# A rewritten last normalization, with gates on TensorE, and a wide rank count in the expert route

### Which function is being tuned?

```python
def hierarchical_moe(h, w_group, b_group, w_expert, b_expert, w_gate, w_up, w_down):
    pg = softmax(h @ w_group + b_group)              # 4 groups, top 1
    g_prob, g_idx = lax.top_k(pg, 1)
    le = (h @ w_expert + b_expert).reshape(N, N_GROUPS, EXPERTS_PER_GROUP)[arange(N), g_idx[:, 0]]
    e_prob, e_local = lax.top_k(softmax(le), TOP_K)  # 2 of the 8 experts of that group
    gates = g_prob * e_prob / e_prob.sum(-1, keepdims=True)
    # tokens sorted by expert into blocks of 128 rows: place = start of the expert + rank of the token in it
    ...
    ys = lax.map(expert_block, (xs, block_expert)).reshape(n_rows, D)
    ys = ys * row_gate[:, None]
    out = zeros((N + 1, D)).at[row_tok].add(ys)[:N]

x = layer_norm(DEEPNORM_ALPHA * x + (1 + g2) * y, ln_g, ln_b)    # the last one is the output
```

### What was edited?

In `route`, loops over the 8 tiles become single operations over all tiles; `both` is made from the two one-hot choices ahead of `oh`; a running sum over tiles, `upto`, is made on VectorE; and TensorE computes `rank` with two wide matmuls and `total` with one, in place of 36 and 8 narrow ones. `route` runs three times.

`residual_norm` is replaced by `last_norm`, unrolled over the 8 tiles. The two gated expert rows are added on TensorE by matmuls with diagonal matrices of the gates; sums and sums of squares come from ScalarE; all loads have buffers of their own; all gathers are issued by GpSimd in a row, and the stores are issued by SyncE. Lines of `last_norm` that are alike in the old function appear as context.

```diff
-def residual_norm(nc, name, x, mod, part, ln_g, ln_b, alpha, x_out, *, y=None, experts=None, nxt=None, by_columns=False):
...
+def last_norm(nc, name, x, mod, part, ln_g, ln_b, alpha, x_out, experts, ident_dram):
+    HALF, DEEP = D // 2, 4
     with Stage(nc, name) as st:
+        ident, each = st.sb("ident", [P, P]), st.sb("each", [P, 2, TILES, P])
         gate, g, b = (st.sb(n, [P, D]) for n in ("gate", "g", "b"))
+        xt, first, second = (st.sb(n, [P, TILES, D]) for n in ("xt", "first", "second"))
+        z, o, spare = st.sb("z", [P, DEEP, D]), st.sb("o", [P, DEEP, D]), st.sb("spare", [P, 2, D])
+        places, gates = st.sb("places", [P, 2, TILES], U32), st.sb("gates", [P, 2, TILES])
+        total, mean, square, inv, rstd = (st.sb(n, [P, TILES]) for n in ("total", "mean", "square", "inv", "rstd"))
+        y = [st.ps(f"y{j}", [P, D]) for j in range(DEEP)]
+        p_in, e_in, gate_in, c_in = (st.sem(n) for n in ("p_in", "e_in", "gate_in", "c_in"))
+        x_in, y_in, o_st = ([st.sem(f"{n}{t}") for t in range(TILES)] for n in ("x_in", "y_in", "o_st"))
+        scaled, one_added, y_done, gated, z_done, summed, mean_done = (
+            st.sem(n) for n in ("scaled", "one_added", "y_done", "gated", "z_done", "summed", "mean_done"))
+        squared, eps_added, inv_done, root_done, centred, o_done = (
+            st.sem(n) for n in ("squared", "eps_added", "inv_done", "root_done", "centred", "o_done"))
         with st.block() as block:
             @block.sync
             def _(sp):
+                sp.dma_start(places[:, :, :], experts[1]).then_inc(p_in, 16)
+                sp.dma_start(ident[:, :], ident_dram).then_inc(e_in, 16)
+                sp.dma_start(gates[:, :, :], experts[2]).then_inc(e_in, 16)
+                for t in range(TILES):
+                    sp.dma_start(xt[:, t], x[t * P:(t + 1) * P, :]).then_inc(x_in[t], 16)
+                for t in range(TILES):
+                    sp.wait_ge(o_done, t + 1)
+                    sp.dma_start(x_out[t * P:(t + 1) * P, :], o[:, t % DEEP]).then_inc(o_st[t], 16)
+                for t in range(TILES):
+                    sp.wait_ge(o_st[t], 16)
+            @block.gpsimd
+            def _(pool):
+                pool.wait_ge(p_in, 16)
+                for t in range(TILES):
+                    for k, dst in enumerate((first, second)):
+                        pool.indirect_dma_start(out=dst[:, t], out_offset=None, in_=experts[0],
+                                                in_offset=bass.IndirectOffsetOnAxis(ap=places[:, k, t:t + 1], axis=0)).then_inc(y_in[t], 16)
+            @block.tensor
+            def _(pe):
+                pe.wait_ge(scaled, 1)
+                for t in range(TILES):
+                    if t >= DEEP:
+                        pe.wait_ge(gated, t - DEEP + 1)
+                    pe.wait_ge(y_in[t], 32)
+                    for n in range(2):
+                        for k, src in enumerate((first, second)):
+                            last = pe.matmul(y[t % DEEP][:, n * HALF:(n + 1) * HALF], each[:, k, t], src[:, t, n * HALF:(n + 1) * HALF],
+                                             start=k == 0, stop=k == 1)
+                    last.then_inc(y_done, 1)
+            @block.scalar
+            def _(act):
+                act.dma_start(gate[:, :], mod[0, part * D:(part + 1) * D].partition_broadcast(P)).then_inc(gate_in, 16)
+                for dst, src in ((g, ln_g), (b, ln_b)):
+                    act.dma_start(dst[:, :], src.partition_broadcast(P)).then_inc(c_in, 16)
+                def add_up(t):
+                    act.wait_ge(z_done, t + 1)
+                    if t > 0:
+                        act.wait_ge(summed, t)
+                    act.activation(spare[:, 0], z[:, t % DEEP], ACT.Copy, accum_out=total[:, t:t + 1]).then_inc(summed, 1)
+                def spread(t):
+                    act.wait_ge(mean_done, t + 1)
+                    if t > 0:
+                        act.wait_ge(squared, t)
+                    act.activation(spare[:, 1], z[:, t % DEEP], ACT.Square, bias=mean[:, t:t + 1], accum_out=square[:, t:t + 1]).then_inc(squared, 1)
+                def root(t):
+                    act.wait_ge(inv_done, t + 1)
+                    act.activation(rstd[:, t:t + 1], inv[:, t:t + 1], ACT.Sqrt).then_inc(root_done, 1)
+                for t in range(TILES + 2):
+                    if t >= 2:
+                        root(t - 2)
+                    if t < TILES:
+                        add_up(t)
+                    if 1 <= t <= TILES:
+                        spread(t - 1)
             @block.vector
             def _(dve):
+                def combine(t):
+                    j = t % DEEP
+                    dve.wait_ge(y_done, t + 1)
+                    if t >= DEEP:
+                        dve.wait_ge(squared, t - DEEP + 1)
+                    dve.tensor_tensor(z[:, j], y[j][:, :], gate[:, :], ALU.mult).then_inc(gated, 1)
+                    dve.wait_ge(x_in[t], 16)
+                    dve.wait_ge(gated, t + 1)
+                    dve.scalar_tensor_tensor(z[:, j], xt[:, t], alpha, z[:, j], ALU.mult, ALU.add).then_inc(z_done, 1)
+                def centre(t):
+                    dve.wait_ge(summed, t + 1)
+                    dve.tensor_scalar(mean[:, t:t + 1], total[:, t:t + 1], -1.0 / D, None, ALU.mult).then_inc(mean_done, 1)
+                def inverse(t):
+                    dve.wait_ge(squared, t + 1)
+                    dve.tensor_scalar(inv[:, t:t + 1], square[:, t:t + 1], 1.0 / D, LN_EPS, ALU.mult, ALU.add).then_inc(eps_added, 1)
+                    dve.wait_ge(eps_added, t + 1)
+                    dve.reciprocal(inv[:, t:t + 1], inv[:, t:t + 1]).then_inc(inv_done, 1)
+                def normed(t):
+                    j = t % DEEP
+                    if t >= DEEP:
+                        dve.wait_ge(o_st[t - DEEP], 16)
+                    dve.scalar_tensor_tensor(o[:, j], z[:, j], mean[:, t:t + 1], g[:, :], ALU.add, ALU.mult).then_inc(centred, 1)
+                    dve.wait_ge(root_done, t + 1)
+                    dve.wait_ge(centred, t + 1)
+                    dve.scalar_tensor_tensor(o[:, j], o[:, j], rstd[:, t:t + 1], b[:, :], ALU.mult, ALU.add).then_inc(o_done, 1)
+                dve.wait_ge(e_in, 32)
+                dve.tensor_tensor(each[:, :, :, :].rearrange("p k t q -> p (k t) q"), ident[:, :].unsqueeze(1).to_broadcast([P, 2 * TILES, P]),
+                                  gates[:, :, :].rearrange("p k t -> p (k t)").unsqueeze(2).to_broadcast([P, 2 * TILES, P]), ALU.mult).then_inc(scaled, 1)
+                dve.wait_ge(gate_in, 16)
+                dve.tensor_scalar(gate[:, :], gate[:, :], 1.0, None, ALU.add).then_inc(one_added, 1)
+                dve.wait_ge(one_added, 1)
+                for t in range(TILES + 2):
+                    if t >= 2:
+                        inverse(t - 2)
+                    if t < TILES:
+                        combine(t)
+                    if 1 <= t <= TILES:
+                        centre(t - 1)
+                    if t == 2:
+                        dve.wait_ge(c_in, 32)
+                    if t >= 2:
+                        normed(t - 2)
...
@@ -1818,7 +1800,7 @@
         hot = [sb(f"hot{k}", [P, T, E]) for k in range(2)]
         diff, ediff, den, gt = sb("diff", [P, T]), sb("ediff", [P, T]), sb("den", [P, T]), sb("gt", [P, 2, T])
         oh = [sb(f"oh{k}", [P, T, G, E]) for k in range(2)]
-        both = sb("both", [P, T, N_EXPERTS])
+        both, upto = sb("both", [P, T, N_EXPERTS]), sb("upto", [P, T, N_EXPERTS])
         cnt, over, nb, cum, start = sb("cnt", [P, N_EXPERTS]), sb("over", [P, N_EXPERTS, T]), sb("nb", [P, N_EXPERTS]), sb("cum", [P, N_EXPERTS]), sb("start", [P, N_EXPERTS])
         place, prod, pf, pu = sb("place", [P, T, N_EXPERTS]), sb("prod", [P, T, N_EXPERTS]), sb("pf", [P, 2, T]), sb("pu", [P, 2, T], U32)
         key, order, cap, largest, extra = (sb(n, [P, X]) for n in ("key", "order", "cap", "largest", "extra"))
@@ -1855,14 +1837,12 @@
                 step(dve.tensor_reduce(m[:, :], lg[:, :, 0:G], AX.X, ALU.max))
                 step(dve.tensor_tensor(gs[:, :, :], lg[:, :, 0:G], col(m[:, :], G), ALU.subtract), "gs")
-                step(dve.tensor_scalar(gfirst[:, :, :], gs[:, :, :], 0.0, None, ALU.is_equal))
-                step(dve.tensor_tensor(gfirst[:, :, :], gfirst[:, :, :], over_t(rank_g), ALU.mult))
+                step(dve.scalar_tensor_tensor(gfirst[:, :, :], gs[:, :, :], 0.0, over_t(rank_g), ALU.is_equal, ALU.mult))
                 step(dve.tensor_reduce(m[:, :], gfirst[:, :, :], AX.X, ALU.max))
                 step(dve.tensor_tensor(og[:, :, :], gfirst[:, :, :], col(m[:, :], G), ALU.is_equal))
-                for t in range(T):
-                    step(dve.tensor_tensor(sel[:, t], lg[:, t, G:].rearrange("p (g e) -> p g e", g=G),
-                                           og[:, t].unsqueeze(2).to_broadcast([P, G, E]), ALU.mult))
```

(55 more changed lines are left out.)

### What did one profiled run look like?

How to read it: one execution, slowest core, us unless ns; L and a number is a source line. 1 busy time by engine, 2 the same in 40 slices (tenths; PEclk the granted TensorE clock), 3 DMA queues, 4 the chain that set the end, 5 groups by cost and what they waited for, 6 DMA issues and landing times. The chain is left out here.

```text
span 4221.3 us, 48752 instructions
## 1 busy us (share of the span) xinstructions
PE 3503.5 (83%) x18938; PEld 1971.7 (47%) x18938; DVE 1605.4 (38%) x2673; ACT 868.7 (21%) x1875; POOL 243.0 (6%) x278
## 2 busy tenths in 40 slices
PE   8999987499998798999865999958999386939970
PEld 3444644244443345777442444424557284526640
DVE  4742745100000775666440000015436753621116
ACT  0002710011110224555000111112335321001111
POOL 1002000200000100000002000000000000020002
PEclk9999998699999899999967999988999698959985
DMA  9953031599995610000317999944210403129964
GB/s 378 359 194 124 2 137 55 210 426 427 426 421 206 200 45 2 1 1 2 156 36 300 427 426 426 422 186 160 71 52 2 152 3 135 70 92 420 420 259 149
DMA packets 177021, 842.22 MB, mean 200 GB/s; under 512 B 53695, under 2 KB 60479, under 8 KB 130722
## 3 DMA queue, kind: packets, MB, share of 16 engines
q1 hardware_dynamic: 141698, 735.14, 43.6%
q0 software_dynamic: 21856, 58.35, 3.9%
q10 hardware_dynamic: 13248, 45.67, 2.7%
HBM read 758.33 MB, written 97.20 MB: 203 GB/s over the span
## 5 line engine op out<-in xcount | busy, mean ns | idle before, releaser
L395 PE MATMUL front_acc<-front_hT,front_wt 128*128 128x512 f32 x512 | 223.7, 598 | 5.6 <-DMA front_wt<-in_na_w_qkv 5.6
L1233 PE MATMUL n_acc<-n_wt,n_hT 128*128 128x512 f32 (+2 forms) x512 | 191.1, 530 | 0.7 <-ACT n_hT L1273 0.7
L201 DVE TENSOR_REDUCE gqa_top<-gqa_scores 128x1 f32<-128x1024 f32 x128 | 150.9, 1220 | 101.5 <-PE gqa_scores L149 101.5
L232 ACT ACTIVATE gqa_probs<-gqa_scores,gqa_top 128x1024 f32<-128x1024 f32 x128 | 142.5, 1113 | 168.3 <-DVE gqa_top L201 168.2
L2155 PE MATMUL m0x_gp<-m0x_w,m0x_xT 128*128 128x512 f32 (+1 forms) x512 | 172.2, 600 | 1.5 <-DVE m0x_xT L2231 0.7
L2155 PE MATMUL m1x_gp<-m1x_w,m1x_xT 128*128 128x512 f32 (+1 forms) x512 | 171.5, 599 | 1.5 <-issue 0.7
L2180 PE MATMUL m1x_yp<-m1x_w,m1x_hidT 128*128 128x512 f32 (+1 forms) x512 | 169.3, 594 | 2.1 <-ACT m1x_hidT L2241 2.1
L2180 PE MATMUL m0x_yp<-m0x_w,m0x_hidT 128*128 128x512 f32 (+1 forms) x512 | 169.3, 594 | 2.1 <-ACT m0x_hidT L2241 2.1
L931 PE MATMUL n_acc<-n_wt,n_hT 128*128 128x512 f32 x384 | 168.7, 599 | 0.7 <-ACT n_hT L949 0.7
L2155 PE MATMUL m0x_up<-m0x_w,m0x_xT 128*128 128x512 f32 (+1 forms) x512 | 168.8, 592 | 0.0
L2155 PE MATMUL m1x_up<-m1x_w,m1x_xT 128*128 128x512 f32 (+1 forms) x512 | 168.8, 592 | 0.0
(11 more groups left out here) (611 smaller groups left out, 5564.9 us busy)
## 6 DMA issues: line engine op xcount, KB each, us to landing
m0x_w<-in_moe_w_gate SPq DMA_DIRECT2D x32, 2048.0 KB, 32.2
m0x_w<-in_moe_w_up SPq DMA_DIRECT2D x32, 2048.0 KB, 32.3
m0x_w<-in_moe_w_down SPq DMA_DIRECT2D x32, 2048.0 KB, 32.6
m1x_w<-in_moe_w_gate SPq DMA_DIRECT2D x32, 2048.0 KB, 33.1
m1x_w<-in_moe_w_up SPq DMA_DIRECT2D x32, 2048.0 KB, 33.1
m1x_w<-in_moe_w_down SPq DMA_DIRECT2D x32, 2048.0 KB, 33.5
v<-in_ada_w SPq DMA_DIRECT2D x40, 1024.0 KB, 12.4
m2x_w<-in_moe_w_gate SPq DMA_DIRECT2D x32, 1024.0 KB, 31.9
```

What stands on the lines that cost most here:

```text
L201: dve.tensor_reduce(top[:, n % 2, h:h + 1], scores[h][:, :], AX.X, ALU.max, negate=True).then_inc(max_ready, 1)
L232: act.activation(probs[:, n % 2, h], scores[h][:, :], ACT.Exp, bias=top[:, n % 2, h:h + 1], accum_out=total[:, n % 2, h:h + 1]).then_inc(p ...
L395: last = pe.matmul(acc[n % 4][:, :], wt[:, c % 2, k, i * P:(i + 1) * P], hT[:, k, half * 512:(half + 1) * 512], start=k == 0, stop=k == KC ...
L1233: last = pe.matmul(acc[c][:, 0:n1 - n0], hT[:, t % 2, k], wt[:, k, n0:n1], start=k == 0, stop=k == KC - 1)
```

### What were the times without the change?

| | before |
|---|---|
| time, median of 3 (lowest to highest) | 4222.93 us (4220.41 to 4227.98) |
| the profiled execution's own time | 4223.14 us |
| its span in the trace | 4221.3 us |
| PE busy | 3503.5 us (83%) |
| DVE busy | 1605.4 us (38%) |
| ACT busy | 868.7 us (21%) |
| POOL busy | 243.0 us (6%) |
| mean granted TensorE clock | 0.906 |

### Faster or slower?

New time over old: 0.9747, so faster.

The changed kernel takes 4115.4 us (median of 4, 4114.39 to 4121.01) against 4222.45 us (median of 4) for the kernel before: the ratio is 0.9747, 95% interval 0.973 to 0.9764, so 107 us less. Its profiled execution took 4115.45 us, with a span of 4113.5 us.

What follows compares the result with a forecast made beforehand. Both places were taken as bound by a serial chain while TensorE has little else to do. Routes save 20 us each, 60 in all, the last norm 41 (116 to about 75): 101 us, so 4122 us, range 4109 to 4139.

Steps and rivals of the forecast that it cites:

- the old chain from the last one-hot choice to the counts: In each route: 23.4 us shrinks to about 5 us, with three matmuls underneath VectorE's steps, saving 18.4 us.
- The merged `sel`: In each route: one wide operation for eight, 1.8 to 0.45 us; with one merged step, 1.6 us saved.
- The path: In each route: the scatter waits for the places and the experts for the scatter, so a shorter route shortens the kernel.
- The head: Last norm's start: places about 3 us, first gathers 6 to 9 later, first tile's matmuls 3.67 us to twice that.
- VectorE's pace: Last norm, after the start: VectorE sets the pace at 5.9 us a tile, 47 us for all eight.
- the four passes: Last norm, each tile on VectorE: four 1024-wide passes of about 1.25 us each, within the 5.9 us a tile.
- the three small steps: Last norm, each tile on VectorE: three small steps beside the four passes, together 5.9 us a tile.
- the first ones held up: Last norm, first tiles: held up by TensorE, 4 us.
- The store and the end: Last norm, after VectorE's last pass: store and end take 5 us.
- The way to end slower: Sixteen serial gathers make the norm 120 us; routes, held by the row-table fill, gain nothing: 4227 us; slower 0.01.

### Why was the prediction right, and which term of it was off?

The kernel fell from 4222.45 to 4115.4 us, 107 us. The prediction said 4122 us, or 101 less, and a range of 4109 to 4139 that holds the result. The routes gave 60.65 us where 60 were forecast, the last norm 45.4 where 41 were.

**Main cause.** The larger part of the gain, 60.65 us, comes from the routes, the other 45.4 from the last norm. Each of the three routes was bound by 44 narrow products on TensorE, for which VectorE waited 17.8 us. With the wide count and all merged steps a route takes 50 us instead of 70, 60.65 us in all. With the narrow count alone put back, the three routes grew by 46.3 us and the kernel took 4164.84 us: the count is three quarters of the routes' gain. With the whole old route put back, the kernel took 4177.36 us, 62 more than changed, on a chip on which the kernel before was 2 us slower too. The narrow products were dear more by their number than by their columns: 88 records of 32 columns took 18.98 us of TensorE, or 0.22 each, and 6 records of up to 256 columns take 2.60, of which two of 256 took 1.22, or 0.61 each for eight times the columns; all this at the same granted clock of 0.50, which is the lower level, 1.2 GHz, after the engine had been idle for 15 to 21 us.

**The route, step by step.** The prediction let the old chain from the last one-hot choice to the counts, 23.4 us, shrink to about 5, and 1.6 us go before it. The trace has 5.0 us: the choice ends near 723.9 and the counts are copied at 728.87. It foresaw that VectorE's own steps and not TensorE would then set the pace, and the copy no longer waits. Twenty us a route were forecast; 20.2, 20.8 and 19.7 were measured. The merged `sel` shows the price of narrow steps on VectorE: 1.78 us for eight operations of 32 elements each, 0.42 for one of 256. The Trainium skill, page "VectorE: DVE Perf Modes", section "The TRN2 errata", states a fixed latency of each instruction that many small tiles pay each time, and (N + 151)/0.96 ns for a float32 add. An estimate by that formula is 191 ns at 32 elements and 424 at 256; the trace agrees, with 0.19 and 0.42 us for such operations.

**The path.** The prediction took it that the scatter waits for the places and the experts for the scatter. That held: the first scatter moved from 760.08 to 739.96, and nothing behind it gave the time back. From the first scatter to the first load of the experts the route takes 23.8 us after the change as it did before (23.7): GpSimd issues 16 scatters, one every 1.27 us. That is now almost half of a route, and the change does not touch it.

**The last norm, step by step.** 75 us were forecast, 70.95 measured; the mechanism held, and the sizes of two terms were off in opposite directions. The forecast's own terms add up to 69 to 75 us, and it took the upper end.
- The head, until VectorE's first pass on a tile: places, gathers and the first products were put at 13 to 19 us. It took 20.48. The gathers were the slow part: the first pair had landed 14.5 us after the stage began, where the forecast had 9 to 12. This hid part of the error in the next term.
- VectorE's pace was put at 5.9 us a tile and was 5.39. This is the term that was mis-sized most: the four passes cost 5.0 as forecast, but the three small steps and gaps only 0.4, since the records of the small steps lie partly over those of the passes around them, and VectorE seldom waits between tiles. Eight tiles, with the first ones held up, took 46.4 us, not 51.
- The store and the end took 4.1 us, not 5.

**What the norm's gain was made of.** The forecast gave only the sum. With the gates back on VectorE the last norm took 81.50 us, and with the statistics back too 89.80, against 70.95 as changed and 116.34 before. So 10.6 us came from the gates on TensorE, 8.3 from the sums on ScalarE, and 26.5 from the frame: a buffer for every load, unrolled and overlapped tiles, stores from another queue, no small loads into a spare buffer ahead of the first gather, and scaling and shifting inside VectorE's last two passes in place of a pass of ScalarE. The frame is the largest part, though the change is named after the gates. Its parts were not run one by one. The trace of the kernel before shows two of the waits that it ends. GpSimd issued the first gather 16.0 us into the stage, behind four such loads one after another; it is now issued after 2.6. And VectorE waited 4.4 us in all for ScalarE's pass. The head became shorter by less than the earlier start, 8.5 us with the frame alone and 2.3 as changed: the gather on the chain now takes 10.64 us to land, where one took 5.29, and the first tile's products come behind it.

**The way to end slower.** Sixteen gathers one after another at 5.29 us, or routes held by something other than the count, did not come about. The gathers were in flight together: GpSimd issued one every 1.25 us, while the median one took 14.9 us to land. Until VectorE's first pass the DMA engines ran at 0.95 of their time and 360 GB/s on average. The routes did wait for the count.

### What carries over to other kernels?

Look first for a long wait of the one engine that carries a serial chain, and ask what the other engine does in it: 44 products of 32 columns at the lower clock cost 19 us a route, the same sums over a 256-wide operand 2.6. Where one engine sets the pace of a stage, price a move to other engines by the passes it takes off that engine, less what it adds in front of the first tile (16.6 us less in the middle, 6.2 more in the head for the gates here). Before crediting the new arithmetic, put it back alone: here the rebuilt frame, with fewer waits between passes and an earlier first gather, was worth more (26.5 us) than either move of work (10.6 and 8.3).

### What did the hardware show that was not expected?

A gather that landed in 5.29 us when few others were in flight took 10.64 us on the chain of the changed kernel, among loads of the residual and other gathers issued in the same few microseconds. The DMA issues of the changed last norm (out<-in, queue, count, KB each, median us from issue to landing):

```profile
n_xt<-sc_x SPq DMA_DIRECT2D x8, 512.0 KB, 16.1
out<-n_o SPq DMA_DIRECT2D x8, 512.0 KB, 2.6
...
n_first<-sc_expert_rows,n_places POOLq DMA_INDIRECT x8, 14.9
```

The first tile's gathers were issued at 4045.14 and 4046.41, while the eight loads of the residual were being issued (from 4043.88, over 5.16 us). So the first tile shares the DMA engines, which were at 0.92 of their time until its products began, with rows that are needed tens of microseconds later. The Trainium skill, page "DMA: Bandwidth & Descriptors", section "SWDGE vs HWDGE vs iDMA", says that each DMA engine takes its queues in turn. The trace agrees so far as the gathers and the loads of the residual, from two queues, have landing times of the same size, 14.9 and 16.1 us. That this sharing is why the gathers took longer is likely, but not shown: whether holding back the later tiles' loads would bring the first tile in sooner was not run.

TensorE began the last norm at the lower clock (granted 0.50, or 1.2 GHz) after 28.48 us without work: its first two records of 512 columns took 2.05 us, and two later ones 1.02. By an estimate from the trace the lower level cost the head about 2.1 us: 5.73 us for the first tile's eight records, against 3.67 for eight of 512 columns in the last experts before the change, at a granted clock of 1.00, or 2.4 GHz.
